# Expert stage of a two-block layer: the last norm by chunks, b2 at the start of the accumulators, two weight units loaded ahead, small loads in the weights' queue

### What is the reference?

```python
x = layer_norm(DEEPNORM_ALPHA * x + gt1 * mo, ln1_g[l], ln1_b[l])
h = x * (1.0 + sc2) + sh2
f = moe_ffn(h.reshape(-1, D_MODEL), w_router[l], b_router[l], w1[l], b1[l], w2[l], b2[l]).reshape(x.shape)
x = layer_norm(DEEPNORM_ALPHA * x + gt2 * f, ln2_g[l], ln2_b[l])

def moe_ffn(h, w_router, b_router, w1, b1, w2, b2):
    logits = h.astype(f32) @ w_router.astype(f32) + b_router.astype(f32)
    top_val, top_idx = lax.top_k(logits, TOP_K)          # 4 of 32
    gates = jax.nn.softmax(top_val, axis=-1)
    ...
    def expert_block(args):
        tok_b, e = args
        xb = h[tok_b]
        u = xb @ w1[e] + b1[e]                            # 1024 x 2048
        glu = jnp.minimum(u[:, 0::2], SWIGLU_LIMIT)
        lin = jnp.clip(u[:, 1::2], -SWIGLU_LIMIT, SWIGLU_LIMIT)
        act = glu * jax.nn.sigmoid(SWIGLU_ALPHA * glu) * (lin + 1.0)
        return act @ w2[e] + b2[e]                        # 1024 x 1024
    ...                                                   # out[token] += gate * y
```

### What does the change do?

- **Mixer's end and h.** Each chunk of `xT` is signalled when its last operation is done (`x_part`), and ScalarE instead of VectorE makes that chunk of `h3`. VectorE's memsets at this place go: `ye` and `selgT` are cleared by GpSimd, `zero` is gone, `b1` has 32 partitions and needs no clearing.
- **Router.** Eight matmuls with `wr` stationary (32 columns) and 256 tokens moving write four partial sums to four groups of 32 partitions; ScalarE copies them out, and two matmuls with a constant `fold` add them and turn them. ScalarE calls Exp once early.
- **Loads.** `grids`, `b2` and `b1` move from GpSimd's queue to that of the weights, ahead of job 0's units 3, 4, 5. Behind these, units 4 and 5 of job 16 are loaded to two buffers of their own, and the loop skips them. TensorE's loop is split into jobs 0 to 15, job 16 written out, and the rest.
- **Accumulators.** The matmuls of `b2` with the gates open the four banks in place of zeros, before job 0.
- **End.** ScalarE multiplies `xT` by alpha before the loop. Residual, sum, centring, squares (now on ScalarE), scaling, bias (now on ScalarE) and the store run by chunks.

The core of the diff:

```diff
@@ mixer_vector
     for c in range(DC):
-        ins = v.tensor_scalar(xT[:, c, :], xT[:, c, :], par("ln1_g", c), par("ln1_b", c), ALU.mult, ALU.add)
-    ins.then_inc(g["x_mixed"].sem, g["x_mixed"].one())
+        v.tensor_scalar(xT[:, c, :], xT[:, c, :], par("ln1_g", c), par("ln1_b", c), ALU.mult, ALU.add).then_inc(
+            g["x_part"].sem, g["x_part"].one())
@@ moe_loads
-    for j in (1, 2, 0, 3, 4, 5):
...
+    for dst, what in (("grids", g["grids_dram"]), ("b2", g["b2_dram"][0]), ("b1", g["b1_dram"][0])):
+        sp.dma_start(g[dst][:, :], what).then_inc(g["late_in"].sem, g["late_in"].one())
+    for j in (3, 4, 5):
+        unit(0, j, g["slots"][j]).then_inc(landed(j).sem, landed(j).unit)
+    for j, s in zip((4, 5), g["extra_in"]):
+        unit(KEPT, j, g["extra"][j]).then_inc(s.sem, s.one())
...
-    with sp.Fori(1, turns) as t:
+    with sp.Fori(1, KEPT) as t:
+        job(t, range(E_UNITS))
+    job(KEPT, range(4))
+    with sp.Fori(KEPT + 1, turns) as t:
+        job(t, range(E_UNITS))
@@ moe_tensor
-    for t in range(TC):
-        for k in range(DC):
-            mm = nc.tensor.matmul(flat[4][:, t * N_EXPERTS:(t + 1) * N_EXPERTS], g["h3"][:, k, t * P:(t + 1) * P],
-                                  g["wr"][:, k, :], start=(k == 0), stop=(k == DC - 1))
+    for k in range(DC):
+        q = k // 2
+        if k % 2 == 0:
+            pe.wait_ge(g["h_made"].sem, g["h_made"].at(None, q + 1))
+        mm = nc.tensor.matmul(flat[4][32 * q:32 * q + 32, 0:T], g["wr"][:, k, :], g["h3"][:, k, :],
+                              start=(k % 2 == 0), stop=(k % 2 == 1))
...
-    for b in range(4):
-        nc.tensor.matmul(flat[b], g["zero"][:, 0:P], g["zero"][:, :], start=True, stop=False, skip_group_check=True)
+    def start_sums(first):
...
+        for n in range(first, first + 4):
+            nc.tensor.matmul(g["bank"][n // 2][:, n % 2, :], g["b2"][:, n * P:(n + 1) * P], g["gT"][:, :],
+                             start=(n % 2 == 0), stop=False, skip_group_check=True)
...
     gather().then_inc(g["ga_done"].sem, 1)
+    start_sums(0)
     pe.wait_ge(g["ga_out"].sem, g["ga_out"].at(None, 0))
     turn_gathered().then_inc(g["gb_done"].sem, 1)
...
+    start_sums(4)
...
     pe.wait_ge(g["all_out"].sem, 1)
-    scatter()
...
-    for n in range(DC):
-        mm = nc.tensor.matmul(g["bank"][n // 2][:, n % 2, :], g["b2"][:, n * P:(n + 1) * P], g["gT"][:, :],
-                              start=False, stop=True, skip_group_check=True)
...
-    pe.wait_ge(g["res_out"].sem, g["res_out"].at(None, 4))
+    scatter(True)
+    for n, c in enumerate(END_ORDER):
+        pe.wait_ge(g["res_out"].sem, g["res_out"].at(None, n + 1))
+        mm = nc.tensor.matmul(g["bank"][4][:, 0, :], ones, g["xT"][:, c, :], start=(n == 0), stop=(n == DC - 1))
@@ moe_scalar
+    for c in range(DC):
+        act.wait_ge(g["x_part"].sem, g["x_part"].at(None, c + 1))
+        ins = nc.scalar.activation(g["h3"][:, c, :], g["xT"][:, c, :], ACT.Identity, scale=g["mod"][:, SC2 + c, 0:1],
+                                   bias=g["mod"][:, SH2 + c, 0:1])
...
+    for i in range(4):
+        act.wait_ge(g["fin_centred"].sem, g["fin_centred"].at(None, i + 1))
+        nc.scalar.activation(g["fin"][:, 2 * i:2 * i + 2, :], g["xT"][:, 2 * i:2 * i + 2, :], ACT.Square).then_inc(
+            g["fin_squared"].sem, g["fin_squared"].one())
@@ moe_vector
+    for n, c in enumerate(END_ORDER):
+        dve.wait_ge(g["acc_done"].sem, g["acc_done"].at(None, n // 4 + 1))
+        v.scalar_tensor_tensor(out=xT[:, c, :], in0=g["bank"][c // 2][:, c % 2, :], scalar=mod[:, GT2 + c, 0:1], in1=xT[:, c, :],
+                               op0=ALU.mult, op1=ALU.add).then_inc(g["res_out"].sem, g["res_out"].one())
...
     for i in range(4):
-        for j in range(2):
-            c = 2 * i + j
-            ins = v.tensor_scalar(fin[:, c, :], g["bank"][i][:, j, :], mod[:, GT2 + c, 0:1], None, ALU.mult)
...
+        v.scalar_tensor_tensor(out=both, in0=row(g["bank"][4][:, 0, :], 2), scalar=-1.0 / D, in1=both, op0=ALU.mult,
+                               op1=ALU.add).then_inc(g["fin_centred"].sem, g["fin_centred"].one())
...
+        v.scalar_tensor_tensor(out=xT[:, c, :], in0=xT[:, c, :], scalar=mp[:, a:a + 1], in1=g["finrow"][:, 0, :],
+                               op0=ALU.mult, op1=ALU.mult).then_inc(g["fin_scaled"].sem, g["fin_scaled"].one())
@@ program, sync
-            sp.dma_start(out, shared["xT"][:, :, :]).then_inc(out_done.sem, out_done.one())
+            for i in range(4):
+                sp.wait_ge(moe["x_done"].sem, 2 * i + 2)
+                sp.dma_start(out[:, 2 * i:2 * i + 2, :], shared["xT"][:, 2 * i:2 * i + 2, :]).then_inc(out_done.sem, out_done.one())
```

More of the change, by code:

```diff
@@ L1074, in mixer_signals @@
     g["ctx_in"] = Signal(ctx, nc, "ctx_in", 1, 16)
+    g["x_part"] = Signal(ctx, nc, "x_part", DC)
 def mixer_memory(ctx, nc, g):
@@ L2252, in mixer_vector @@
     for c in range(DC):
-        ins = v.tensor_scalar(xT[:, c, :], xT[:, c, :], par("ln1_g", c), par("ln1_b", c), ALU.mult, ALU.add)
-    ins.then_inc(g["x_mixed"].sem, g["x_mixed"].one())
-    dve.wait_ge(g["x_mixed"].sem, g["x_mixed"].at(None, 1))
+        v.tensor_scalar(xT[:, c, :], xT[:, c, :], par("ln1_g", c), par("ln1_b", c), ALU.mult, ALU.add).then_inc(
+            g["x_part"].sem, g["x_part"].one())
+    dve.wait_ge(g["x_part"].sem, g["x_part"].at(None, DC))
+    dve.sem_inc(g["x_mixed"].sem, g["x_mixed"].one())
 N_EXPERTS = 32
@@ L2265 @@
 E_UNITS = 6
+KEPT = 16
 LIMIT, SIG_ALPHA = 7.0, 1.702
@@ L2269 @@
 MOE_CONST_WIDTH = 0
-for _name, _width in (("tri", P), ("slot", SLOTS), ("b_router", N_EXPERTS)):
+for _name, _width in (("tri", P), ("slot", SLOTS), ("fold", N_EXPERTS), ("b_router", N_EXPERTS)):
     MOE_CONST[_name] = (MOE_CONST_WIDTH, MOE_CONST_WIDTH + _width)
@@ L2278, in moe_constants @@
     part = np.arange(P)
-    return np.concatenate([part[:, None] < part[None, :], np.broadcast_to(np.arange(SLOTS), (P, SLOTS))],
-                          axis=1).astype(np.float32)
+    return np.concatenate([part[:, None] < part[None, :], np.broadcast_to(np.arange(SLOTS), (P, SLOTS)),
+                           part[:, None] % N_EXPERTS == np.arange(N_EXPERTS)[None, :]], axis=1).astype(np.float32)
 def moe_grids():
@@ L2291, in moe_signals @@
     for name, per, base in (
-        ("h_made", 1, 0), ("turned_out", 2, 0), ("turns_set", 1, 0), ("zeros_set", 1, 0), ("odds_ready", 1, 0),
+        ("h_made", 4, 0), ("turned_out", 2, 0), ("turns_set", 1, 0), ("zeros_set", 1, 0), ("odds_ready", 1, 0),
         ("e_unit", E_UNITS, E_UNITS), ("sel_ready", 1, 1), ("gt_out", 1, 1), ("glu_ready", 2, 0), ("sig_ready", 2, 0),
         ("ye_out", 1, 1), ("moe_step", 4, 0),
-        ("acc_done", 1, 0), ("res_out", 4, 0), ("fin_sum", 2, 0), ("fin_squared", 1, 0), ("fin_root", 1, 0),
-        ("x_done", 1, 0),
+        ("acc_done", 2, 0), ("res_out", DC, 0), ("fin_sum", 2, 0), ("fin_centred", 4, 0), ("fin_squared", 4, 0), ("fin_root", 1, 0),
+        ("fin_scaled", DC, 0), ("x_done", DC, 0),
     ):
@@ L2302, in moe_signals @@
         ("bsel_ready", "x_squared", 1), ("selg_ready", "h_ready", 0), ("hid_ready", "decay_sum", 0),
-        ("jobs_set", "conv_centred", 0), ("route_done", "qk_sum", 0), ("turned", "qk_swapped", 0), ("chosen", "qk_normed", 0),
+        ("jobs_set", "conv_centred", 0), ("route_done", "qk_sum", 0), ("tiles_done", "ret_weighed", 0), ("tiles_out", "ret_o_out", 0), ("turned", "qk_swapped", 0), ("chosen", "qk_normed", 0),
         ("ranked", "k_twice", 0), ("gates_set", "qk_ready", 0), ("gates_turned", "att_scores", 0), ("gates_out", "att_exp", 0),
@@ L2307, in moe_signals @@
         g[name] = follow(hyb[spent], DEPTH * hyb[spent].per + base, 2 if name == "turned" else 1)
+    g["extra_in"] = [follow(g["start_in"], g["start_in"].per, 1), Signal(ctx, nc, "extra_in", 1, 16)]
 def moe_memory(ctx, nc, g):
@@ L2319, in moe_memory @@
     sb("b2", [D], parts=N_EXPERTS)
-    sb("b1", [2 * D_FF])
+    sb("b1", [2 * D_FF], parts=N_EXPERTS)
     sb("grids", [2 * GRID + 1])
@@ L2323, in moe_memory @@
     sb("h_tok", [TC, D])
-    sb("zero", [2 * T])
     for name in ("logit", "above", "equal", "count", "chosen_map", "odds"):
@@ L2353, in moe_memory @@
     sb("ye", [4 * P])
-    sb("fin", [DC, T])
     sb("finrow", [2, T])
+    sb("tiles", [T])
+    extra = sb("extra", [2, DC * UNIT])
+    g["extra"] = {4: extra[:, 0], 5: extra[:, 1]}
+    g["fin"] = g["h3"]
 def moe_turns(eng, g):
@@ L2364, in moe_loads, with unit @@
 def moe_loads(sp, nc, g):
-    def unit(e, j):
+    def unit(e, j, slot):
         if j < 4:
@@ L2369, in unit @@
             src = rows.rearrange("o (p c) n -> p (o c) n", c=4)[:, 2 * (j % 2):2 * (j % 2) + 2, :]
-            return sp.dma_start(g["slots"][j].rearrange("p (c n) -> p c n", c=2), src)
+            return sp.dma_start(slot.rearrange("p (c n) -> p c n", c=2), src)
         rows = g["w2"][0, bass.ds(e, 1), (j - 4) * 4 * P:(j - 3) * 4 * P, :]
```

(161 more changed lines are left out.)

17 lines of the change are left out of this document (2 added, 15 removed).

### What does the profiler show before the change?

How to read it: one execution, slowest core, us unless ns; L and a number is a source line. 1 busy time by engine, 2 the same in 40 slices (tenths; PEclk the granted TensorE clock), 3 DMA queues, 4 the chain that set the end, 5 groups by cost and what they waited for, 6 DMA issues and landing times.

```text
span 2776.8 us, 42095 instructions
## 1 busy us (share of the span) xinstructions
PE 2600.2 (94%) x18026; PEld 1735.9 (63%) x18026; DVE 972.7 (35%) x2009; ACT 550.6 (20%) x1047; POOL 149.1 (5%) x126
## 2 busy tenths in 40 slices
PE   7999999998999999999987888799999999999996
PEld 6867878887875887888877786433333333333333
DVE  1772463211475264313666554411111111111112
ACT  2100232301101233301334222111111111111111
POOL 0050000000050000001012220000000000000000
PEclk9999999999999999999999999799999999999998
DMA  6545323344455323344400003599999999999993
GB/s 225 212 174 190 121 91 121 122 152 154 168 196 197 137 91 122 122 160 171 151 2 4 4 4 148 225 424 428 429 428 428 429 428 428 429 428 429 428 429 133
DMA packets 134611, 636.01 MB, mean 229 GB/s; under 512 B 5089, under 2 KB 5377, under 8 KB 108593
## 3 DMA queue, kind: packets, MB, share of 16 engines
q1 hardware_dynamic: 133232, 628.86, 56.9%
q0 software_dynamic: 1248, 5.21, 0.5%
HBM read 633.00 MB, written 1.05 MB: 228 GB/s over the span
## 4 chain that ended last, share of the span: by engine, by line
PE 73%; DMA 19%; DVE 5%; ACT 2%; issue 1%; SPq 0%; DVEq 0%; ACTq 0%
PE bank L265 25%; DMA ring<-in_w 18%; PE bank L2496 9%; PE bank L455 6%; PE bank L1401 5%; PE bank L477 4%; PE bank L286 4%; PE bank L1336 4%; PE bank L2524 3%; PE bank L1623 1%; PE bank L353 1%; PE bank L2465 1%; PE bank L2451 1%; PE bank L2487 1%; DVE ring L2148 1%
## 5 line engine op out<-in xcount | busy, mean ns | idle before, releaser
L265 PE MATMUL bank<-hT,ring 128*128 128x256 f32 x3136 | 693.5, 381 | 13.2 <-DVE hT L706 13.2
L265 PEld LDWEIGHTS bank<-hT,ring 128*128 128x128 f32 x3136 | 595.3, 191 | 106.4 <-DVE hT L706 15.0
L2496 PE MATMUL bank<-ring,hsel 128*64 128x512 f32 x2112 | 463.2, 593 | 13.5 <-DMA ring<-in_w 13.5
L2496 PEld LDWEIGHTS bank<-ring,hsel 128*64 128x64 f32 x2112 | 149.5, 137 | 321.6 <-issue 284.5
L2748 DVE TENSOR_SCALAR glu<-bank 128x256 f32<-128x256 f32 x66 | 28.0, 424 | 763.7 <-PE bank L2496 760.3
L2524 PE MATMUL bank<-ring,hidT 128*64 128x512 f32 x1056 | 233.9, 595 | 22.7 <-ACT hidT L2587 22.7
L1401 PE MATMUL bank<-ring 64*64 64x64 f32 (+1 forms) x5760 | 178.3, 228 | 40.6 <-DVE ring L2135 17.7
L739 DVE SCALAR_TENSOR_TENSOR a_buf<-v_pad,par,a_buf 128x256 f32<-128x256 f32 x480 | 215.8, 529 | 0.0
L1401 PEld LDWEIGHTS bank<-ring 64*64 64x64 f32 x5760 | 166.8, 140 | 53.0 <-issue 18.5
L2524 PEld LDWEIGHTS bank<-ring,hidT 128*64 128x64 f32 x1056 | 72.6, 137 | 161.2 <-issue 132.2
L2578 ACT ACTIVATE sig<-glu 128x256 f32<-128x256 f32 x66 | 27.5, 417 | 466.9 <-DVE glu L2748 466.9
(11 more groups left out here) (422 smaller groups left out, 2502.9 us busy)
## 6 DMA issues: line engine op xcount, KB each, us to landing
ring<-in_w SPq DMA_DIRECT2D x198, 2048.0 KB, 22.0
ring<-in_w_in SPq DMA_DIRECT2D x66, 2048.0 KB, 7.8
ring<-in_w_ada SPq DMA_DIRECT2D x12, 2048.0 KB, 8.0
ring<-in_w_ret_out SPq DMA_DIRECT2D x8, 2048.0 KB, 7.8
ring<-in_w_out SPq DMA_DIRECT2D x6, 2048.0 KB, 7.7
ring<-in_w_conv_out SPq DMA_DIRECT2D x4, 2048.0 KB, 8.6
ring<-in_w_attn_out SPq DMA_DIRECT2D x4, 2048.0 KB, 8.2
cons<-in_cons_dram SPq DMA_DIRECT2D x1, 1473.0 KB, 8.4
```

Of the source, the lines that this page charges most:

```text
L265: mm = nc.tensor.matmul(out[:, j, :], w[:, k, col + j * P:col + (j + 1) * P], rhs[:, k, :], start=(k == 0), stop=(k == DC - 1))
L2496: mm = nc.tensor.matmul(half(flat[4 + b], side), g["hsel"][:, 2 * (j % 2) + k, j // 2, :], w[:, at:at + UNIT], start=False, stop=(j == 3 a ...
```

### What were the times without the change?

| | before |
|---|---|
| time, median of 3 (lowest to highest) | 2782.4 us (2780.29 to 2784.05) |
| profiled execution: its time, its span | 2778.6 us, 2776.8 us |
| TensorE matmul busy | 2600.2 us, 94% of the span |
| VectorE, ScalarE busy | 972.7 us (35%), 550.6 us (20%) |
| chain that ended last | PE 73%, DMA 19%, DVE 5%, ACT 2% |
| L2496, the `w1` matmuls of the experts | 463.2 us busy, 2112 instructions; idle before them 13.5 us, all on DMA |
| L2524, the `w2` matmuls | 233.9 us busy; idle before them 22.7 us, on ACT |
| weights' loads (`ring<-in_w`) | 198 of 2048 KB, 22.0 us from issue to landing |

### What happened to the run time?

Faster: a run takes 1.3% less time than it did.

| | before | after |
|---|---|---|
| time, median (lowest to highest) of 4 | 2781.56 us (2780.29 to 2784.05) | 2746.82 us (2744.69 to 2747.60) |
| ratio, with its 95% interval | | 0.9873 (0.9856 to 0.9890) |
| profiled execution: its time, its span | 2778.6 us, 2776.8 us | 2746.3 us, 2744.5 us |
| idle of TensorE before the `w1` matmuls, on weights | 13.5 us | 0 |

What follows compares the result with a forecast made beforehand. The prediction took the expert stage as bound by weight transfers. Its 18 us for the loop and 16 us for the end sum to 34 us, of which it kept 32 for unseen waits: 2750 us, range 2741 to 2764.

Steps and rivals of the forecast that it cites:

- a loop that ends earlier: Expert loop: weight loads end near 2708 us instead of 2726.5, TensorE 10 us behind, so it ends some 18 us earlier.
- a shorter end: Stretch behind the loop, which took 40 us: 17 us saved by the terms, 16 after new handovers.
- handovers: New handovers between chunks in the end: they lower its saving from 17 to 16 us.
- up to the residual: Start of the end: b2's matmuls leave it, saving 3.7 us.
- residual and sum: In the end: residual and first sum overlap, saving about 7 us more.
- centring, squares and second sum: In the end: centring and squares overlap with the second sum, saving about 4 us.
- the rest with the store: Last part of the end: scaling and store by chunks save 3 us.
- the two middle terms: In the end: residual and sum overlapping, about 7 us, and centring and squares with the second sum, about 4.
- The loop was bound by the weights: Expert stage: a job's 12.58 MB take 29.4 us at 428 GB/s, while TensorE needs 28.5 us for a turn.
- TensorE follows the loads by 10 us as before: End of the expert loop: TensorE finishes 10 us behind the last weight load, as in the kernel before.
- Routing shorter by 8 to 10 us: Router and accumulator opening before the loop: first job 8 to 10 us earlier, near 1772 us.
- Slower by fresh instruction loads in the split loops, or by a stall of 2.5 us in each later turn: Slower case, TensorE's split loops: the cost in 16 later turns eats the gain, ending near 2790 us; chance 0.03.

### Why was the prediction right, and where it was off?

The prediction named 2750 us with a range of 2741 to 2764; 2746.8 us was measured. That the total came so near is in part luck. It was the sum of two terms, 18 us for a loop that ends earlier and 16 us for a shorter end. Measured were 12.2 us (the last job's copy at 2724.2 us instead of 2736.4) and 20.2 us: one term too large by 6 us, the other too small by 4.

**The main cause: the end.** Of 32.3 us between the two spans, 20.2 were saved behind the last job, where 40.4 us became 20.3. Of the rest, 7.5 were saved between the norm's root and the first job and 6.7 in the loop, and 2.1 lost ahead of the root. With the old end put back on the changed kernel the end took 36.2 us, and the time rose from 2746.8 to 2761.5 us. So the new end (residual, sum, centring, squares, scaling and store by chunks, with squares and bias on ScalarE and alpha multiplied ahead of the loop) is worth 15.9 us, and the other 4.2 go with `b2`'s matmuls, 3.7 us long. The prediction gave 17 us by its terms, which add up to 17.7, and 16 after handovers. In its order: up to the residual 3.7 predicted and 4.5 measured, residual and sum 7 and 7.3, centring, squares and second sum 4 and 5.4, the rest with the store 3 and 3.0.

What it left out was the clock in the two sums of eight matmuls. Fed by chunks they take 3.72 us each instead of 5.63 and 5.35, and the granted clock from 2725 to 2740 us was 1.0, where it was 0.77 before from 2745 to 2770 us. Before, TensorE had stood idle for 6.2 and 5.2 us ahead of them. That is 3.5 us of the 12.6 that the two middle terms gave; without it they are 9.1 us, less than the 11 predicted for overlap alone.

**The loop was bound by the weights: right for the kernel before, from its 14th turn on.** Its first 13 turns took 28.46 us without waits, the later ones about 29.37 us. With nothing but the two early units (4.9 us of transfer each) added to the kernel before, the loop fell from 955.4 to 945.1 us and the time from 2780.4 to 2772.2 us. The queue moved 428 GB/s throughout. The Trainium skill, "DMA: Bandwidth & Descriptors", section "Where 436 GB/s comes from", gives 435 GB/s as the ceiling of the ports into SBUF; the trace's 428 lies just below it. The same section has about 358 GB/s as what binds transfers between HBM and SBUF. The traces differ from that: these loads from HBM held 428 GB/s with one core at work, and the measurement decides.

**TensorE follows the loads by 10 us as before: the number held, the reason did not.** The loads ended near 2713.6 us and the last job's copy came 10.6 us later, against 9.9 us before. But TensorE no longer waited for them: its idle time before the `w1` matmuls on weights went from 13.5 us to 0. The prediction took TensorE's turn as 28.5 us. It became 28.76, since the bias matmuls were cut to 32 rows. The first load of 32 rows and the first of 128 rows behind it start after 0.81 us of idle time instead of 0.29, and each transition costs 0.15 us: 0.30 us in a turn, 9.5 us in 32 turns. With 128 rows put back, both gaps are gone and the turn is 28.46 us. The Trainium skill, "TensorEngine Tiling (Array Packing)", section "Key Properties", says that a change of tiling mode drains the engine. The gaps agree with that; that it is a drain which fills them, no run here shows.

That the slower turns cost nothing in the total was chance, as they ended together with the transfers. With the bias matmuls on 128 rows again and nothing else gained, the kernel took 2747.5 us, with waits for weights in the five turns up to job 16's own and in the last six. With two of job 16's `w1` units loaded with an eighth of their bytes and the bias on 32 rows, it took 2744.6 us, and its stretch from the norm's root to the last job was unchanged (981.16 us against 981.19). Of these three runs only the one with both shortened that stretch, by 5.9 us, at 2742.4 us. So the two bounds lie within about a microsecond of each other. An earlier first job moves both: in the run with the old end, whose clock stayed up ahead of it, the same stretch was 976.05 us.

**Routing shorter by 8 to 10 us: near, but the clock took part of it.** The first job began 7.5 us earlier, counted from the norm's root. The router's result was there 8.4 us earlier, but the `b2` matmuls that replaced the zeros came at the lower clock (granted 0.50, 3.7 us for four), as did the bias matmuls and the start of job 0, whose `w1` matmuls took 15.4 us instead of 13.73. In two of six traces with the new routing the clock stayed up there, and the stretch was 26.4 us instead of 32.5 to 34.1. The loads too fell behind: the prediction had them running on from 1777 us, but the queue had to wait for job 0's first free slot until 1780.9 us (2.1 us of it because this execution reached the root later), and their end, predicted near 2708 us, came near 2713.6. With the 9.9 us of before behind it, that alone would put the last job's copy near 2723.5 us; TensorE, which no longer waited, came to 2724.2. These are the 6 us by which the loop term was too large.

**Slower by fresh instruction loads in the split loops, or by a stall of 2.5 us in each later turn: did not happen.** With the loops split and nothing else of the change but the two units, turns without waits stayed at 28.46 us. No run shows a stall of 2.5 us.

### What carries over to other kernels?

When a loop's two bounds lie close together, write down both before pricing a change: a gain on one shows only up to the other, and a loss on the idle one stays hidden until the next change uncovers it. Compare the length of a turn without waits before and after, also where only the transfers were meant to change. In a serial tail, handing over by chunks gives overlap and can, beyond it, keep TensorE's clock up: here 3.5 us came that way. And when a total comes out near, compare it term by term: here a loop term 6 us too large and an end term 4 us too small nearly cancelled.

### What did the runs show of the hardware?

- Cutting a matmul's contraction from 128 to 32 rows between matmuls of 128 made it no faster (1.86 us for eight instructions instead of 1.72) and cost 0.15 us at each border. The same 0.81 us of idle time stands in both kernels before the first weight load of 64 rows, that of the `scatter` matmuls, in each job; what it costs there was not measured.
- The same routing code, reached with other timing, ran with TensorE at 2.4 GHz or at 1.2 GHz (granted clock 1.00 or 0.50 from 1765 to 1770 us): 26.4 us or 32.5 us. What decides it was not isolated.
- Where two bounds are near, freed transfer time can be lost for lack of room: with 8.6 us less to load and the bias on 128 rows, the queue stood idle for 3.9 of the 10 us behind job 16's loads (2230 to 2240 us), as all six slots were taken.
